# A bidirectional scan taken in pairs of pieces, with alternating column halves and one unread product per pair

**Profile.** How to read it: one execution, slowest core, us unless ns; L and a number is a source line. 1 busy time by engine, 2 the same in 40 slices (tenths; PEclk the granted TensorE clock), 3 DMA queues, 4 the chain that set the end, 5 groups by cost and what they waited for, 6 DMA issues and landing times.

```text
span 4465.8 us, 66515 instructions
## 1 busy us (share of the span) xinstructions
PE 4259.9 (95%) x26227; PEld 3709.7 (83%) x26227; DVE 3101.2 (69%) x4740; ACT 1807.3 (40%) x2814; POOL 1552.8 (35%) x1005
## 2 busy tenths in 40 slices
PE   7979999999989999999999999999999999989998
PEld 4856755779989999999989877789889877877997
DVE  4766657559887988788878555488478545555873
ACT  4345411233334554333345345355355333323542
POOL 2044224314887656777721110211111110112121
PEclk8989999999999999999999999899999999999999
DMA  4133521224876779999933222133323332102332
GB/s 180 48 109 116 184 74 51 94 89 147 265 240 208 263 287 394 372 385 388 366 110 105 94 90 67 43 100 100 96 94 105 95 103 78 46 35 67 101 100 75
DMA packets 232190, 665.74 MB, mean 149 GB/s; under 512 B 22519, under 2 KB 88455, under 8 KB 229704
## 3 DMA queue, kind: packets, MB, share of 16 engines
q1 hardware_dynamic: 110528, 389.87, 26.2%
q0 software_dynamic: 38752, 142.90, 8.7%
q10 hardware_dynamic: 82600, 128.71, 8.0%
HBM read 593.24 MB, written 68.16 MB: 148 GB/s over the span
## 4 chain that ended last, share of the span: by engine, by line
PE 75%; DVE 15%; POOL 3%; issue 3%; ACT 3%; DMA 2%; ACTq 0%; DVEq 0%; POOLq 0%; SPq 0%
PE ps L258 14%; PE ps L260 14%; PE ps L259 14%; PE ps L2714 5%; PE ps L2716 5%; PE ps L2715 5%; DVE r L227 2%; PE ps L1598 2%; DVE A L2029 2%; PE ps L3749 1%; PE ps L1677 1%; DVE A L2328 1%; POOL r L227 1%; DVE A L2329 1%; DMA A<-in_w_mod 1%
## 5 line engine op out<-in xcount | busy, mean ns | idle before, releaser
L258 PE MATMUL ps<-r,r 128*128 128x384 f32 (+1 forms) x3944 | 1452.9, 368 | 21.5 <-POOL r L227 11.0
L259 PE MATMUL ps<-r,r 128*128 128x384 f32 (+1 forms) x3944 | 1435.2, 364 | 0.0
L260 PE MATMUL ps<-r,r 128*128 128x384 f32 (+1 forms) x3944 | 1435.0, 364 | 0.0
L227 DVE TENSOR_TENSOR r<-A,r 128x1024 fp32r<-128x1024 f32 x436 | 604.1, 1387 | 717.7 <-ACT r L221 710.4
L221 ACT ACTIVATE r<-A 128x1024 fp32r<-128x1024 f32 x513 | 542.3, 1058 | 1203.0 <-PE ps L260 1012.4
L258 PEld LDWEIGHTS ps<-r,r 128*128 128x128 f32 x3944 | 745.0, 189 | 117.6 <-issue 21.3
L259 PEld LDWEIGHTS ps<-r,r 128*128 128x128 f32 x3944 | 744.6, 189 | 81.7 <-issue 3.6
L260 PEld LDWEIGHTS ps<-r,r 128*128 128x128 f32 x3944 | 744.1, 189 | 81.3
L274 ACT ACTIVATE r<-A 128x512 fp32r<-128x512 f32 (+1 forms) x796 | 474.3, 611 | 498.3 <-DVE A L2402 232.8
L2714 PE MATMUL ps<-r,r 128*128 128x256 f32 x2128 | 601.0, 282 | 3.5 <-DVE A L2878 2.6
L2716 PE MATMUL ps<-r,r 128*128 128x256 f32 x2128 | 600.4, 282 | 0.0
(11 more groups left out here) (532 smaller groups left out, 5580.9 us busy)
## 6 DMA issues: line engine op xcount, KB each, us to landing
A<-in_pu SPq DMA_DIRECT2D x128, 512.0 KB
A<-in_pv SPq DMA_DIRECT2D x128, 512.0 KB
A<-in_f1i SPq DMA_DIRECT2D x88, 512.0 KB, 3.5
A<-in_f2i SPq DMA_DIRECT2D x88, 512.0 KB, 3.6
A<-in_w_in SPq DMA_DIRECT2D x48, 512.0 KB
acts<-A ACTq DMA_DIRECT2D x128, 192.0 KB
gates<-A ACTq DMA_DIRECT2D x8, 3072.0 KB, 11.8
A<-gates ACTq DMA_DIRECT2D x32, 768.0 KB
```

The costliest lines, as they stand in the source:

```text
L227: e.tensor_tensor(self.vr(at + 1024, 1024), self.v(self.st0 + 1024 * (u % RS), 1024), self.vr(at, 1024).bitcast(F32), ALU.subtract).then_i ...
L258: t.matmul(o, hi, xh, start=first and k == k0, stop=False)
L259: t.matmul(o, hi, xl, start=False, stop=False)
L260: m = t.matmul(o, lo, xh, start=False, stop=final and k == K - 1)
```

**Old kernel.**

- median of 3 runs: 4471.69 us (4469.23 to 4474.16)
- the profiled execution, its span: 4467.58 us, 4465.8 us
- busy over the span: PE, DVE, ACT, POOL: 95%, 69%, 40%, 35%
- from 280 to 380 us: products L1110, L1111, busy: 50.7, 50.1 us
- there: PE idle before L1110, mostly for DVE L1167: 13.8 us
- granted clock, 280 to 290, 290 to 300, after 300 us: 0.50, 0.94, 1.00
- DMA share, 310 to 380 us: at most 0.02

**Reference program.**

```python
def ssd_scan(x, dt, a_head, b_mat, c_mat, h0):
    ...
    a_cum = jnp.cumsum(a, axis=-1)
    l_intra = jnp.exp(segsum(a))
    y_diag = jnp.einsum('bclgn,bcsgn,bgrcls,bcsgrp->bclgrp', cc, bc, l_intra, xdt)
    ...
    y_off = jnp.einsum('bclgn,bcgrpn,bgrcl->bclgrp', cc, prev_states, jnp.exp(a_cum))
    y = (y_diag + y_off).reshape(bsz, seqlen, g, r, p)
    return y, final_state

def ssd_bidir(xs, bm, cm, dt_f, dt_b, a_f, a_b, h0_f, h0_b):
    y_f, s_f = ssd_scan(xs, dt_f, a_f, bm, cm, h0_f)
    y_b, s_b = ssd_scan(fl(xs), fl(dt_b), a_b, fl(bm), fl(cm), h0_b)
    return y_f + fl(y_b), s_f, s_b
```

**Change tried.** A pair is now two heads of one output bank in one direction: pair p holds pieces 2p and 2p+1, and the products alternate between the lower and the upper 64 columns of the array. The buffers of queries and weights are released apart ("queried", "weighed"), where one signal released both. The state products come first and wait only for the queries; the weight products follow. ScalarE takes the exponential of the sums two pieces ahead, GpSimd takes the weights of the odd pieces and VectorE of the even ones, and the product of B and C for the next group is made two pairs ahead. After the products of each pair from the third on, one product of 512 columns is written to PSUM bank 6, where nobody reads it.

```diff
+    def piece(self, m):
+        o, d, hh = m // 4, m // 2 % 2, m % 2
+        return o, d, hh, 2 * o + hh
+
     def prod_t(self, t):
         S, L, PS = self.S, self.L1, self.PS
-        for o in range(8):
-            g = o // 2
...
+        for p in range(16):
...
+            if p == 0 or p % 4 == 2 and p < 14:
+                g = (p + 2) // 4
...
+            for m in (2 * p, 2 * p + 1):
+                o, d, hh, h = self.piece(m)
...
+                if m >= 4:
+                    t.wait_ge(*S.at("decay", m - 4))
+                    t.wait_ge(*S.at("decay min", m - 4))
...
+                t.matmul(PS[self.SUMS[m % 4]][:, :], one, self.v(L.ACT, 512)[rows, :], start=True, stop=True).then_inc(*S.on("t", "sums", m))
+            if p:
+                self.products_t(t, p - 1)
         self.products_t(t, 15)
 
-    def products_t(self, t, h):
+    def products_t(self, t, p):
         S, L, PS = self.S, self.L1, self.PS
...
-        for d in range(2):
-            t.wait_ge(*S.at("queries", 2 * h + d))
-            t.wait_ge(*S.at("weights", 2 * h + d))
+        for m in pair:
+            t.wait_ge(*S.at("queries", m))
+        for c in range(4):
+            for m in pair:
+                o, d, hh, h = self.piece(m)
+                out = PS[o % 2][64 * hh:64 * hh + 64, 128 * c:128 * c + 128]
+                mm = t.matmul(out, self.v(self.state(d, c) + 64 * h, 64), self.v(L.WK + 512 * (m % 4) + 128 * c, 128), start=d == 0 and c == 0, stop=False)
+                if c == 3:
+                    mm.then_inc(*S.on("t", "queried", m))
...
+        for m in pair:
+            t.wait_ge(*S.at("weights", m))
         for c in range(4):
-            out = PS[o % 2][64 * hh:64 * hh + 64, 128 * c:128 * c + 128]
-            for d in range(2):
-                i = (2 * h + d) % 4
-                t.matmul(out, self.v((L.XDF, L.XTOK)[d] + 1024 * c + 64 * h, 64), self.v(L.WK + 2048 + 512 * i + 128 * c, 128), start=d == 0, stop=False)
-                m = t.matmul(out, self.v(self.state(d, c) + 64 * h, 64), self.v(L.WK + 512 * i + 128 * c, 128), start=False, stop=d == 1)
-        m.then_inc(*S.on("t", "products", h))
+            for m in pair:
+                o, d, hh, h = self.piece(m)
+                out = PS[o % 2][64 * hh:64 * hh + 64, 128 * c:128 * c + 128]
+                mm = t.matmul(out, self.v((L.XDF, L.XTOK)[d] + 1024 * c + 64 * h, 64), self.v(L.WK + 2048 + 512 * (m % 4) + 128 * c, 128), start=False, stop=d == 1 and c == 3)
+                if c == 3:
+                    mm.then_inc(*S.on("t", "weighed", m))
+        S.mark("t", "products", p)
+        if p >= 2:
+            self.warm_t(t, 6, 1)
 
     def prod_a(self, a):
...
+        for m in range(2):
+            self.decay_a(a, m)
+        for m in range(32):
+            a.wait_ge(*S.at("decay min", m))
+            dm = self.v(L.WK + 2048 + 512 * (m % 4), 512)
+            a.activation(dm, dm, ACT.Exp).then_inc(*S.on("a", "decay exp", m))
+            if m < 30:
+                self.decay_a(a, m + 2)
...
+    def decay_a(self, a, m):
+        S, L = self.S, self.L1
+        a.wait_ge(*S.at("sums", m))
+        if m >= 4:
+            a.wait_ge(*S.at("queried", m - 4))
+        a.activation(self.v(L.WK + 512 * (m % 4), 512), self.PS[self.SUMS[m % 4]][:, :], ACT.Exp).then_inc(*S.on("a", "decay", m))
...
+    def weigh(self, e, who, m):
...
+        e.wait_ge(*S.at("cbm", o // 2))
+        e.wait_ge(*S.at("decay exp", m))
+        e.tensor_tensor(dm, dm, self.v(L.WKB + 1024 * (o // 2 % 2) + 512 * d, 512), ALU.mult).then_inc(*S.on(who, "weights", m))
+
     def prod_v(self, v):
...
+            for m in (2 * p, 2 * p + 1):
+                o, d, hh, h = self.piece(m)
+                dm = L.WK + 2048 + 512 * (m % 4)
+                v.wait_ge(*S.at("decay", m))
+                if m >= 4:
+                    v.wait_ge(*S.at("weighed", m - 4))
+                for c in range(4):
+                    v.tensor_scalar(self.v(dm + 128 * c, 128), PS[self.SUMS[m % 4]][:, 128 * c:128 * c + 128], self.v(L.AC + 32 * c + 16 * d + h, 1), 0.0,
+                                    ALU.subtract, ALU.min).then_inc(*S.on("v"))
+                S.mark("v", "decay min", m)
+            self.weigh(v, "v", 2 * p)
...
+            if p % 4 == 3 and p < 15:
+                self.mask_v(v, (p + 1) // 4)
+            if p % 2 and p >= 3:
+                self.y_v(v, (p - 3) // 2)
...
     def prod_g(self, g):
...
+        for p in range(16):
+            for m in (2 * p, 2 * p + 1):
+                ea = self.v(L.WK + 512 * (m % 4), 512)
+                g.wait_ge(*S.at("decay", m))
+                g.tensor_tensor(ea, ea, self.v(L.CHC + 512 * (p // 4), 512), ALU.mult).then_inc(*S.on("g", "queries", m))
+            self.weigh(g, "g", 2 * p + 1)
```

More of the change, by code:

```diff
@@ L1056 @@
     SUMS = (3, 4, 5, 7)
+    def piece(self, m):
+        o, d, hh = m // 4, m // 2 % 2, m % 2
+        return o, d, hh, 2 * o + hh
     def prod_t(self, t):
         S, L, PS = self.S, self.L1, self.PS
-        for o in range(8):
-            g = o // 2
-            if o == 0:
+        for p in range(16):
+            if p == 0:
                 t.wait_ge(*S.at("modrow", 6))
@@ L1066, in prod_t @@
                 self.modmm_t(t, 7, 6)
-            if o == 1:
+            if p == 2:
                 self.modtr_t(t, 7, 6)
-            if o % 2 == 0:
+            if p == 0 or p % 4 == 2 and p < 14:
+                g = (p + 2) // 4
                 if g:
@@ L1074, in prod_t @@
                 for c in range(4):
-                    m = t.matmul(PS[2][:, 128 * c:128 * c + 128], self.v(L.CHB + 768 * g + 128 * c, 128), self.v(L.CHC + 512 * g + 128 * c, 128), start=True, stop=True)
-                m.then_inc(*S.on("t", "cb", g))
-            for h in (2 * o, 2 * o + 1):
-                for d in range(2):
[L1079 to L1091, removed]
+                    mm = t.matmul(PS[2][:, 128 * c:128 * c + 128], self.v(L.CHB + 768 * g + 128 * c, 128), self.v(L.CHC + 512 * g + 128 * c, 128), start=True, stop=True)
@@ new lines, in prod_t @@
+                mm.then_inc(*S.on("t", "cb", g))
+            for m in (2 * p, 2 * p + 1):
+                o, d, hh, h = self.piece(m)
+                if m == 0:
+                    t.wait_ge(*S.at("sum rows"))
+                if m in (1, 2):
+                    t.wait_ge(*S.at("modset", (6, 5)[m - 1]))
+                if m >= 4:
+                    t.wait_ge(*S.at("decay", m - 4))
+                    t.wait_ge(*S.at("decay min", m - 4))
+                rows = slice(32 * (m % 4), 32 * (m % 4) + 32)
+                one = self.cst("ident", 32 * (m % 4) + 16 * d + h, 1)[rows, :].to_broadcast([32, 128])
+                t.matmul(PS[self.SUMS[m % 4]][:, :], one, self.v(L.ACT, 512)[rows, :], start=True, stop=True).then_inc(*S.on("t", "sums", m))
@@ L1092, in prod_t @@
+            if p:
+                self.products_t(t, p - 1)
         self.products_t(t, 15)
-    def products_t(self, t, h):
+    def products_t(self, t, p):
         S, L, PS = self.S, self.L1, self.PS
[L1096 to L1099, removed]
+        pair = (2 * p, 2 * p + 1)
+        if p % 2 == 0 and p >= 4:
+            t.wait_ge(*S.at("y", p // 2 - 2))
+        for m in pair:
[7 more added lines that the diff above has]
+                    mm.then_inc(*S.on("t", "queried", m))
+        if p == 0:
@@ L1133, in prod_a, with mask_v @@
             self.part_hi(a, self.v(L.XR[k], 512), L.XN2 + 512 * k, 512, "xn hi", k)
+    def decay_a(self, a, m):
[4 more added lines that the diff above has]
+        a.activation(self.v(L.WK + 512 * (m % 4), 512), self.PS[self.SUMS[m % 4]][:, :], ACT.Exp).then_inc(*S.on("a", "decay", m))
+    def mask_v(self, v, g):
+        S, L = self.S, self.L1
+        v.wait_ge(*S.at("cb", g))
+        if g >= 2:
+            v.wait_ge(*S.at("weights", 8 * (g - 2) + 6))
+            v.wait_ge(*S.at("weights", 8 * (g - 2) + 7))
+        for d in range(2):
+            cb = self.v(L.WKB + 1024 * (g % 2) + 512 * d, 512).rearrange("p (c t) -> p c t", c=4)
+            v.tensor_tensor(cb, self.PS[2][:, :].rearrange("p (c t) -> p c t", c=4),
+                            self.cst(("triF", "triB")[d]).unsqueeze(1).to_broadcast([128, 4, 128]), ALU.mult).then_inc(*S.on("v", "cbm d", g, d))
+        S.mark("v", "cbm", g)
+    def weigh(self, e, who, m):
+        S, L = self.S, self.L1
+        o, d, hh, h = self.piece(m)
+        dm = self.v(L.WK + 2048 + 512 * (m % 4), 512)
+        e.wait_ge(*S.at("cbm", o // 2))
+        e.wait_ge(*S.at("decay exp", m))
+        e.tensor_tensor(dm, dm, self.v(L.WKB + 1024 * (o // 2 % 2) + 512 * d, 512), ALU.mult).then_inc(*S.on(who, "weights", m))
     def prod_v(self, v):
@@ L1139, in prod_v @@
         self.modset_v(v, 6, 4)
-        for o in range(8):
-            g = o // 2
-            if o == 1:
+        self.mask_v(v, 0)
+        for p in range(16):
+            if p == 2:
                 self.modset_v(v, 7, 6)
[L1144 to L1171, removed]
```

(7 more changed lines are left out.)

**Estimate beforehand.** The prediction took a loop through all engines as the bound from 282 to 376 us: 4.9 us lost in twelve turns, about 2.4 back at the start and 1.8 in the tail, about 0.7 lost; 4473 us, range 4463 to 4484.

**After the run.** About level: a run takes 0.19% more time than it did.

| | before | after |
|---|---|---|
| median of 14 runs | 4471.33 us (4463.90 to 4480.69) | 4477.67 us (4465.30 to 4494.13) |
| ratio | | 1.0019, 95% interval 1.0010 to 1.0027 |
| span of the profiled execution | 4465.8 us | 4477.1 us |
| GpSimd's first query product to the start of the last product pass | 281.3 to 376.2: 94.8 us | 285.5 to 383.0: 97.5 us |
| products of the scan, PE busy by line | 50.7 and 50.1 us, which overlap: 61.2 us together | 18.4 and 19.8 us: 37.9 us together |

The kernel became 0.1 to 0.3% slower. The spans of the two profiled executions differ by 11.3 us, but only 2.7 us of that arose in the scan's output step, from GpSimd's first query product to the start of the last product pass. The kernel after was 4.2 us late when the step began, and 4.4 us came behind it.

The account below looks back on a forecast made before the run.

Parts of the forecast that it names:

- a loop of one turn per pair: In the scan's output step: ScalarE's second exponential waits for the exponential of sums two pieces ahead; 5.9 us a turn.
- The column halves run together: In the scan's products: two products in different column halves run together, leaving eight slots of 0.11 us, about 0.9 us.
- The feared other way: In each turn: with 128 columns weight loads come one by one, 0.87 us more, 4486 us; slower had chance 0.23.
- One turn of the loop: Per pair: products 0.9, unread product two passes of 0.43, sums 1.13, ScalarE 0.59 and 0.63, GpSimd 1.27, handovers 0.5: 5.9 us.
- the handovers: Within each turn, between engines: some 0.5 us of the 5.9 us.
- Twelve turns: Fourth head's sums to last head's: 72.5 us with two later B and C products, against 67.6; 4.9 lost.
- Start: Beginning of the step, half of it at half clock: shorter first products get about 2.4 us back.
- Tail: End of the step: only half of the last pair's products follow the last weights, about 1.8 us back.

**Why the prediction was nearly right, and what its sum left out.**

The prediction said 4473 us, some 0.7 us lost in the step, and a range of 4463 to 4484. Measured were 4477.67 us, 6.3 us more than before. The main cause is a loop of one turn per pair, closed by the order of ScalarE's instructions, with the unread product inside it, which takes back what the shared columns give; falls of TensorE's granted clock then make most of the step's loss (in the first profile 1.6 of 2.7 us in a single turn). The loop: ScalarE takes the second exponential of a pair's odd piece only after the first exponential of the next pair, whose sums wait on TensorE behind the weight products of the pair before and the unread product. One number shows it: with ScalarE's order altered alone, everything else of the change kept, the kernel took 4452.15 us, 0.9960 of the kernel before, where the change as made has 1.0019. Another cause of the long turns, VectorE and GpSimd slowing each other down, falls: with the unread product put behind the sums VectorE's weights still took 1.5 us, and a turn went from 5.91 to 4.86.

- **The column halves run together.** Foreseen from twelve passes in column quarters that took 3.63 us where about 10 were needed one by one. Sixteen weight passes took 1.09 us after, against 0.11 us each before. The feared other way, weight loads one by one that give this back, did not come. With the halves head by head instead of alternating the passes took 1.55 us and each turn 0.46 us more.
- **One turn of the loop takes 5.9 us.** The mechanism was foreseen, with its length from the durations before; measured 5.91 us. That the sum hit this closely is partly luck: the unread product was too small in it (0.86 us; 1.06 from its start to that of the sums), the products as well (0.9; 1.02), and the handovers were too large; they cancelled. With the unread product moved behind the sums, the same passes made a turn of 4.86 us.
- **The three parts of the step.** Twelve turns: 4.9 us lost by the forecast, 6.7 measured (67.6 to 74.3 us). Start: 2.4 us back by the forecast, 2.9 measured (first query product to the fourth pair's sums, 16.9 to 14.0 us). Tail: 1.8 us back by the forecast, 1.1 measured (last sums to the start of the last product pass, 10.3 to 9.2 us). In all 2.7 us lost (94.8 to 97.5 us) where 0.7 was forecast.
- **The step that failed: the sum took the granted clock as 1.00 behind the start, as in the kernel before.** In the first profile of the changed kernel one turn and the tail fell to a clock of 0.50, the lower of its two levels (1.2 and 2.4 GHz). That turn took 7.54 us instead of 5.91, which is 1.6 of the 1.8 us by which the twelve turns missed, and the tail missed 0.7 with such a fall in it. In two more executions the clock fell four times, and the step took 100.3 us, 5.5 more than before. The missing term was thus 2 to 5 us. The unread product keeps the clock up only in part: without it, in one profile, the clock stood at 0.50 for 76 of the step's 103 us, at 6.68 us a turn where a turn at 1.00 was 4.86, and the median was 4473.34 us, level with the kernel before.
- **Where the gain of the products went.** TensorE's products shrank from 61 to 38 us, time counted once where passes overlap (the two lines of the profile before, 50.7 and 50.1 us, overlap), but what remained of the path is a chain through four engines that the new order made one pair long. In the kernel before the comparable round had taken 5.64 us a head. What the products gave back, the unread product and the wait of ScalarE for the next sums took again.

What stays open: the interval of the ratio means 4.5 to 12 us, the step's own growth was 2.7 to 5.5 us in three profiles. More falls of the clock in other executions would explain the rest. Every run's mean granted clock over the whole kernel is known, and it points that way: 0.9716 on average in the fourteen runs of the changed kernel, 0.9733 in 29 runs of the kernel before, while among the runs of either kernel a mean lower by 0.001 goes with about 3.3 us more. That makes some 6 us, an estimate from these figures. It does not say where in the kernel the clock fell, nor which of clock and time led. Nor does a single profile show that the step's growth carries to the end, which the prediction took for granted: in the two executions with a step of 100.3 us the spans were 4467.1 and 4465.6 us, beside 4465.8 before.

**What to carry to other kernels.**

When one engine's work is shortened, write down the loop that remains, engine by engine, with the order in which each in-order engine takes its instructions; here a prefetch on ScalarE, two pieces ahead, closed that loop, and putting it behind the pair's own second exponentials took 4477.67 us down to 4452.15. A product that only keeps the clock up should stand where TensorE waits anyway: ahead of the sums it cost 1.05 us of every turn, behind them nothing at full clock. The two together were not tried. Where two lines of a profile take turns and overlap, as the products did before, their busy times do not add up: 50.7 and 50.1 us were 61.2. And a wait's named releaser can be a neighbour that ends at the same time, so read the program's own wait beside it.

**What was not expected of the hardware.**

TensorE's granted clock of the changed kernel fell to 0.50 for a few microseconds in the middle of turns that were alike, in some of them and not in others. The turn before the fall near 364 us shows the same work and the same pauses as the turn before it. The falls came near 364 and 378 us in one execution and near 303, 323, 361 and 374 us in two others of the same program, whose step began some 6 us earlier; the last two are in the same places of the step in all three. Busy times by stretch of the first (the clock is the third number from the end):

```profile
350.00:360.00 10.00, 6.65 (x70) 3.94 (x64) 9.20 (x21) 4.14 (x8) 7.34 (x6) 1.00 0.01 2
360.00:364.00 4.00, 2.48 (x21) 1.15 (x20) 1.88 (x8) 2.23 (x4) 2.26 (x3) 1.00 0.00 0
364.00:368.00 4.00, 3.85 (x20) 2.21 (x22) 2.44 (x4) 0.00 (x0) 2.91 (x3) 0.57 0.00 0
368.00:377.00 9.00, 6.25 (x58) 3.35 (x58) 5.11 (x15) 4.11 (x8) 4.97 (x4) 1.00 0.01 2
```

VectorE's weights of 512 columns took 0.87 us before and 1.56 us after, where GpSimd's queries run beside them; two of these queries then take 2.94 us in a row instead of twice 1.27. In a turn near 322 us the first query takes 1.27 us, from 321.74; VectorE's weights start 0.22 us behind it and end 0.54 us after it; the second query takes 1.71 us. With ScalarE's order altered VectorE's weights mostly stood at other times and took 0.91 us. The Trainium skill, "SBUF — State Buffer", section "SBUF: two separate sides", says that VectorE and GpSimd share a pair of ports that goes to one of them at a time. The trace agrees: the weights grow by about 0.7 us while the first query runs, and the second query by 0.44 us while the weights end.
